# Fewer gate buffers with fences, pooling on VectorE, and coarser groups of side work in a three-layer transformer kernel

## The edit

- Layer B: `zT` has two pairs of buffers instead of four, so pair q writes where pair q - 2 was. Fences follow: all transposes of the memory attention are placed ahead of zB1 (its probabilities now lie in the buffer of pair 1), `ysplit` 1 ahead of zB2, `ysplit` 3 ahead of zB3, and the eviction of zB2 and zB3 waits for that split. The fence of the memory scores ahead of zB2 goes. The attention rounds have lags of 1700 and 1200 instead of 1400 and 1000. The condition that held prep0 of pairs 2 and 3 in their lane until the scores of pair q - 2 are placed is dropped (ScalarE's wait for them stays).
- Layer A: three groups of gate scans become one, and the lag of the step behind them becomes 14000.
- Third layer: the pooling `pw` moves from GpSimd to VectorE, with multiply and subtract fused. `dho` and its `ysplit` come in the same group, two groups fewer; each pooled product and its `ysplit` too.

```diff
-    p.side(1, (), ("gateA0",), lag=5200)
-    p.side(1, (), ("gateA1",), lag=4000)
-    p.side(1, (), ("gateA",), lag=4000)
-    p.side(1, (), ("gateT",), lag=5200)
+    p.side(1, (), ("gateA",))
+    p.side(1, (), ("gateT",), lag=14000)
...
                lambda u: [("silu", f"zB{u[0] // 2}", u[0] % 2)] + ([("ev", "quB3", 3)] if u[0] == B_HEADS - 1 else []),
-               lag=1400, wait=1000)
+               lag=1700, wait=1200)
...
         for n in range(7):
-            p.side(1, [("asc", 2 * q - 3, TT - 1)] if q >= 2 and n == 0 else (), (f"prep{n}", q), lag=4000 if n in (0, 6) else 2600)
+            p.side(1, (), (f"prep{n}", q), lag=4000 if n in (0, 6) else 2600)
...
     latents(1)
+    p.need(("mtp", "B", 3, 3))
     gated("zB1")
     latents(2)
-    p.need(("msc", "B", 3, 3))
+    p.need(("ysplit", "yB", 1))
     gated("zB2")
     latents(3)
+    p.need(("ysplit", "yB", 3))
     gated("zB3")
...
-    for n in range(len(units) + 8):
-        group, after, split = [], [("rtp", "q", 3)] if n == 0 else [], []
+    for n in range(len(units) + 6):
+        group, after = [], [("rtp", "q", 3)] if n == 0 else []
         for parts in closing:
-            if len(parts) > 1:
+            if parts:
                 group += parts.pop(0)
-            elif parts:
-                split += parts.pop(0)
...
-                closing.append([[("dhs", h)], [("dhr", h)], [("dho", h)], [("ysplit", "yC", 4 + h)]])
+                closing.append([[("dhs", h)], [("dhr", h)], [("dho", h), ("ysplit", "yC", 4 + h)]])
...
-        p.side(0, after, *group, *split, lag=2600)
+        p.side(0, after, *group, lag=2600)
...
-        p.side(1, [("gateG", "gC0"), ("nrow", "m2"), ("dsc", g, TT - 1)], ("pp", g), *([("ysplit", "yC", g - 1)] if g else []))
-    p.side(1, (), ("ysplit", "yC", POOL_GROUPS - 1))
+        p.side(1, [("gateG", "gC0"), ("nrow", "m2"), ("dsc", g, TT - 1)], ("pp", g), ("ysplit", "yC", g))
...
-        self.zT = [two[:, 1, 0:2, :], at.take(2, SEQ), two[:, 1, 4:6, :], Layout(self.arena, ARENA - 2048).take(2, SEQ)]
-        mprob_b = two[:, 0, 0:2, :].rearrange("p a b -> p (a b)")
+        self.zT = [at.take(2, SEQ), Layout(self.arena, ARENA - 2048).take(2, SEQ)]
...
-                      "B": [mprob_b[:, n * N_MEM:(n + 1) * N_MEM] for n in range(3)]}
+                      "B": [self.zT[1].rearrange("p a b -> p (a b)")[:, n * N_MEM:(n + 1) * N_MEM] for n in range(3)]}
...
-    if name == "zB2":
-        return [m.full(("msc", "B", MEM_HEADS - 1, TT - 1))]
+    if kind == "zB":
+        return [m.at("y_lo", ("ysplit", "yB", 2 * (q - 2) + 1))] if q >= 2 else []
...
+        elif kind == "pw":                      # vector_program; the GpSimd form is removed
+            g = a[0]
+            w, u = 2 ** (g + 1), v.raw_c[:, g, :]
+            cur, n, width = u, 0, 1
+            dve.wait_ge(*m.evicted("uC", g))
+            dve.wait_ge(*m.full(("rtp", "q", 3)))
+            while width < w:
+                dst = v.rot[:, n % 2, :]
+                dve.settle()
+                tensor(dst[:, width:], cur[:, width:], cur[:, 0:SEQ - width], ALU.add)
+                copy(dst[:, 0:width], cur[:, 0:width])
+                cur, width, n = dst, width * 2, n + 1
+            edge = v.rot[:, 2, 0:16]
+            dve.settle()
+            fused(u[:, 16:], cur[:, 16:], 1.0 / w, ALU.mult, u[:, 16:], ALU.subtract)
+            tensor(edge, cur[:, 0:16], v.late_con("inv_count")[:, 16 * g:16 * g + 16], ALU.mult)
+            dve.settle()
+            tensor(u[:, 0:16], edge, u[:, 0:16], ALU.subtract, *m.at("pooled", step))
```

More of the change, by code:

```diff
@@ L1072, in out_of @@
         if kind == "zB":
-            return self.zT[n][:, j, :]
+            return self.zT[n % 2][:, j, :]
         if kind in ("kC", "uC"):
@@ L1741, in scalar_program @@
             elif src == "yB" and k < 8:
-                x = v.zT[k // 2][:, k % 2, :]
+                x = v.zT[k // 2 % 2][:, k % 2, :]
                 act.wait_ge(*m.emptied(("aval", k)))
@@ L1972, in vector_program @@
     dve.wait_ge(m("dma_cols"), 16)
-    g = v.gate_rows
     for step in plan.order:
@@ L2099, in vector_program @@
             dve.wait_ge(*m.emptied(("nrow", "a")))
-            f, row = v.gate_f[32:36, :], v.row["a"]
+            g, f, row = v.gate_rows, v.gate_f[32:36, :], v.row["a"]
             empty = m(f"empty{place.bank}")
@@ L2109, in vector_program @@
             scalar(g[4], f, 0.0, ALU.min)
-        elif kind == "gateA0":
+        elif kind == "gateA":
+            g = v.gate_rows
             dve.wait_ge(*m.at("g_ln", ("gateP",)))
@@ L2116, in vector_program @@
             dve.op.tensor_tensor_scan(g[6], g[7], g[5], 0.0, ALU.mult, ALU.add).then_inc(dve.tick(), 1)
-        elif kind == "gateA1":
             dve.settle()
@@ L2121, in vector_program @@
             dve.op.tensor_tensor_scan(g[3], g[1], g[1], 0.0, ALU.max, ALU.max).then_inc(dve.tick(), 1)
-        elif kind == "gateA":
             dve.settle()
@@ L2212, in vector_program @@
             elif src == "yB":
-                x = v.szT["B"][:, k - 8, :] if k >= 8 else v.zT[k // 2][:, k % 2, :]
+                x = v.szT["B"][:, k - 8, :] if k >= 8 else v.zT[k // 2 % 2][:, k % 2, :]
             else:
@@ L2327, in vector_program @@
             src, place, empty = bank(step)
-            z = v.zT[h // 2][:, h % 2, :]
+            z = v.zT[h // 2 % 2][:, h % 2, :]
             dve.wait_ge(*m.at("silu", ("silu", f"zB{h // 2}", h % 2)))
@@ L2396, in vector_program @@
             src, place, empty = bank(step)
-            gate = v.gT[:, 4 + h, :]
+            g = v.gT[:, 4 + h, :]
             dve.wait_ge(*m.at("gate_sig", ("gateG", "gC4")))
-            fused(gate, gate, 1.0, ALU.add, src, ALU.mult, empty, place.after)
+            fused(g, g, 1.0, ALU.add, src, ALU.mult, empty, place.after)
+        elif kind == "pw":
[16 more added lines that the diff above has]
+            tensor(u[:, 0:16], edge, u[:, 0:16], ALU.subtract, *m.at("pooled", step))
         elif kind == "pp":
@@ L2460, in gpsimd_program @@
             pool.op.tensor_tensor(total, total, v.square_of(norm, n)[1], ALU.add).then_inc(pool.mark(signal, value), 1)
[L2461 to L2484, removed]
         elif kind == "enter":
```

## The computation

```python
def mla_layer(...):                       # layer B, 8 heads
    q_lat, z, mq, mz = split_cols(h @ w_in, [Q_LORA, B_WIDTH, MEM_WIDTH, MEM_WIDTH])
    ...
    attn = chunk_causal_attention(q, k_sh, v_sh).reshape(bsz, s, B_WIDTH)
    y_b = attn * jax.nn.silu(z)
    y_mem = memory_attention(mq, mz, mk, mv, mq_gain)
    return x + jnp.concatenate([y_b, y_mem], axis=-1) @ w_out

def causal_multiscale_pool(u, w_pool, pool_scale):      # windows 2, 4, 8, 16
    for g, w in enumerate(POOL_WINDOWS):
        xg = ug[:, :, g].astype(jnp.float32)
        c = jnp.cumsum(xg, axis=1)
        lag = jnp.pad(c, ((0, 0), (w, 0), (0, 0)))[:, :S]
        cnt = jnp.minimum(pos + 1, w).astype(jnp.float32)[None, :, None]
        outs.append((c - lag) / cnt - xg)
    y = jnp.einsum('bsgc,gcd->bsgd', jnp.stack(outs, axis=2), w_pool)
```

## The kernel as it stood

| | |
|---|---|
| median of 3 runs | 1609.19 us (1605.89 to 1610.16) |
| the profiled execution | 1605.89 us, span 1604.1 us, mean granted clock 0.993 |
| TensorE (PE) busy | 1552.2 us, 97% |
| VectorE (DVE) busy | 890.2 us, 55% |
| ScalarE (ACT) busy | 705.5 us, 44% |
| GpSimd (POOL) busy | 192.1 us, 12% |
| chain of work that ended last | PE 78%, DVE 9%, ACT 5%, issue 3%, POOL 3%, DMA 2% |

### One profiled run, no edit

How to read it: one execution, slowest core, us unless ns; L and a number is a source line. 1 busy time by engine, 2 the same in 40 slices (tenths; PEclk the granted TensorE clock), 3 DMA queues, 4 the chain that set the end, 5 groups by cost and what they waited for, 6 DMA issues and landing times.

```text
span 1604.1 us, 19197 instructions
## 1 busy us (share of the span) xinstructions
PE 1552.2 (97%) x7128; PEld 1239.7 (77%) x7128; DVE 890.2 (55%) x1775; ACT 705.5 (44%) x1607; POOL 192.1 (12%) x157
## 2 busy tenths in 40 slices
PE   7999999999999999999899999999999999999997
PEld 5887777777897877766478878688777888888886
DVE  6467485656465567556448557664455534444343
ACT  6544353333355666555334444442344333333241
POOL 3202020202120000000014004320001100000001
PEclk9999999999999999999999999999999999999998
DMA  5522122323424222121123321234322333333321
GB/s 191 158 74 72 53 80 66 92 66 118 125 67 143 81 62 61 49 71 42 40 79 120 92 67 55 65 105 120 99 84 79 95 103 93 101 96 93 105 93 65
DMA packets 89068, 141.04 MB, mean 88 GB/s; under 512 B 6416, under 2 KB 36496, under 8 KB 88976
## 3 DMA queue, kind: packets, MB, share of 16 engines
q1 hardware_dynamic: 88256, 139.02, 28.5%
q10 hardware_dynamic: 720, 0.81, 0.1%
HBM read 137.71 MB, written 2.10 MB: 87 GB/s over the span
## 4 chain that ended last, share of the span: by engine, by line
PE 78%; DVE 9%; ACT 5%; issue 3%; POOL 3%; DMA 2%; SPq 0%; POOLq 0%; ACTq 0%; DVEq 0%
PE banks L1242 16%; PE banks L1244 16%; PE banks L1243 16%; PE banks L1247 6%; PE banks L1249 6%; PE banks L1248 6%; PE banks L1205 2%; DVE sb_w_split L1927 2%; DVE sb_arena L1936 2%; ACT sb_junk L1512 2%; PE banks L1420 1%; PE banks L1405 1%; PE banks L1368 1%; ACT sb_w_split L1544 1%; DVE sb_arena L1927 1%
## 5 line engine op out<-in xcount | busy, mean ns | idle before, releaser
L1927 DVE TENSOR_TENSOR sb_w_split<-sb_raw,sb_w_split 128x512 fp32r<-128x512 f32 (+4 forms) x530 | 338.7, 681 | 359.8 <-ACT sb_w_split L1544 359.1
L1544 ACT ACTIVATE sb_w_split<-sb_raw 128x512 fp32r<-128x512 f32 (+4 forms) x530 | 288.2, 592 | 425.3 <-PE banks L1244 309.5
L1242 PE MATMUL banks<-sb_actA,sb_w_split 128*128 128x512 f32 x672 | 275.7, 410 | 0.3 <-ACT sb_arena L1604 0.3
L1244 PE MATMUL banks<-sb_actA,sb_w_split 128*128 128x512 f32 x672 | 262.7, 391 | 0.0
L1243 PE MATMUL banks<-sb_actA,sb_w_split 128*128 128x512 f32 x672 | 261.8, 390 | 0.0
L1242 PE MATMUL banks<-sb_actB,sb_w_split 128*128 128x512 f32 (+1 forms) x640 | 248.8, 389 | 4.2 <-DVE sb_actB L1927 2.2
L1244 PE MATMUL banks<-sb_actB,sb_w_split 128*128 128x512 f32 (+1 forms) x640 | 242.9, 379 | 0.0
L1243 PE MATMUL banks<-sb_actB,sb_w_split 128*128 128x512 f32 (+1 forms) x640 | 242.7, 379 | 0.0
L1247 PE MATMUL banks<-sb_w_split,sb_actA 128*128 128x512 f32 (+1 forms) x384 | 153.5, 400 | 12.6 <-DVE sb_w_split L1927 9.2
L1249 PE MATMUL banks<-sb_w_split,sb_actA 128*128 128x512 f32 (+1 forms) x384 | 149.3, 389 | 0.0
L1248 PE MATMUL banks<-sb_w_split,sb_actA 128*128 128x512 f32 (+1 forms) x384 | 149.0, 388 | 0.0
(11 more groups left out here) (206 smaller groups left out, 2061.4 us busy)
## 6 DMA issues: line engine op xcount, KB each, us to landing
sb_raw<-in_a_w_in SPq DMA_DIRECT2D x66, 256.0 KB, 3.0
sb_raw<-in_w_up SPq DMA_DIRECT2D x32, 512.0 KB, 3.6
sb_raw<-in_w_down SPq DMA_DIRECT2D x32, 512.0 KB, 3.7
sb_raw<-in_w_in SPq DMA_DIRECT2D x24, 512.0 KB, 3.6
sb_raw<-in_mem_w_kv SPq DMA_DIRECT2D x16, 512.0 KB, 3.8
sb_raw<-in_w_ckv SPq DMA_DIRECT2D x16, 512.0 KB, 3.7
sb_raw<-in_a_w_in SPq DMA_DIRECT2D x15, 512.0 KB, 3.8
sb_raw<-in_a_w_out SPq DMA_DIRECT2D x12, 512.0 KB, 3.9
```

The lines of the kernel that those rows point to most:

```text
L1242: pe.op.matmul(out, hi[:, cs], x.hi(k), start=i == 0, stop=False)
L1244: t = pe.op.matmul(out, lo[:, cs], x.hi(k), start=False, stop=last_i)
L1544: act.op.activation(hi[:, cs], raw[:, cs], ACT.Copy).then_inc(act.mark(m("w_hi"), 2 * n + part + 1), 1)
L1927: dve.op.tensor_tensor(out, a, b, op).then_inc(dve.mark(*mark) if mark else dve.tick(), 1)
```

## Expected

TensorE was taken to bound the kernel, busy for 1552 of 1604 us; terms of +5, +2, +2 and +1 us sum to +10 on 1609, giving 1619 us, between 1607 and 1636, slower with 0.67.

## Timing with the edit

New time over old: 1.0062, so slower.

| | before | after |
|---|---|---|
| median, first timing (5 runs each) | 1610.13 us | 1619.46 us (1617.76 to 1620.76) |
| ratio, first timing | | 1.0062, 95% interval 1.0049 to 1.0076 |
| medians and ratio, timed again (12 and 6 runs) | 1610.9 us | 1617.33 us, 1.0045, interval 1.0028 to 1.0062 |
| profiled execution: time, span | 1605.89, 1604.1 us | 1615.26, 1613.5 us |
| mean granted clock of that execution | 0.993 | 0.987 |

What follows compares the result with a forecast made beforehand.

Steps and rivals of the forecast that it cites:

- The fences and slower rounds of the latent attention cost 5 us net.: Layer B, 560 to 840 us: slower attention rounds and fewer gate buffers force rounds ahead; net +5 us, an estimate.
- 8 us of forced waits: Latent attention: six to eight rounds forced ahead without product rows between them, about 1.2 us of wait each.
- the give-back: Latent attention: the three products stand later and cover part of the 11 us tail, giving back 3 us.
- the way to the other side: Fences halve layer B's 11 us tail and VectorE runs without GpSimd's traffic: 1601 us; faster by over 0.3% had 0.14.
- The pooling costs 2 us on a busy VectorE.: Third layer: pooling moved from GpSimd to VectorE, which evicts TensorE's banks and splits its weights; +2 us.
- The 14 us of added work: Pooling: about 30 us leave GpSimd, about 14 us more on VectorE, busy for 26 to 28 of 40 us there.
- The gate scans in one piece cost 2 us.: Near 140 us: scans hold VectorE for some 5 us, where TensorE already has a wait of 3 us; +2 us.
- The merged groups of the differential attention cost 1 us.: Differential attention in the third layer: merged groups cost +1 us, with no mechanism given.

## Looking back

### Why the prediction was right in its total and wrong in its terms

The total was right: 1619 us and slower were predicted, 1619.46 us was measured, and 1617.33 us when timed again. That the cost comes by waits of TensorE was right too. Where they cost was not: of the four terms two were too high, one can't be told from zero, and the smallest, which the prediction gave no mechanism, is the main cause. So the agreement of the total is luck.

1. **"The fences and slower rounds of the latent attention cost 5 us net."** The sum was 8 us of forced waits less 3 us given back in the tail. The waits are there: forced transposes open waits of 2.22 and 1.48 us ahead of zB1, and TensorE's idle time from kvB1 to outB0, the output product of layer B, grew from 2.6 to 9.0 us. But with the whole layer B part alone the kernel took 1612.3 us, 1.0008 times before (0.9998 to 1.0019), about 1 us. The failed step is the give-back: it was put at 3 us, and idle time in outB0 fell by 6.1 us, from 11.8 to 5.7. The gate products that the fences hold back stand over more of the attention rounds, so that the order of work leaves 13 of the rounds' transposes to outB0 instead of 16. With the three fences alone the kernel even became faster, 0.9967 (0.9954 to 0.9981). The prediction had named this as the way to the other side (fences that halve the 11 us tail), and for the fences it was the stronger one. What the lags, the shared buffers and the dropped condition give back of that gain was not taken apart.

2. **"The pooling costs 2 us on a busy VectorE."** The pooling on VectorE alone measured 1.0001 (0.999 to 1.0012): nothing. The 14 us of added work were near right only as a gross figure. The pooling's own instructions take 12.7 us on VectorE, but its busy time grew by 6.7 us (890.2 to 896.9), since its other instructions ran faster once GpSimd was idle beside them. TensorE's waits from 985 to 1062 us came to 3.0 us before and 2.9 us with the pooling moved. The failed step is that more work on a busy VectorE must make TensorE wait more. In 985 to 1020 us, first before, then with the pooling moved:

```profile
L1927 DVE TENSOR_TENSOR sb_w_split<-sb_raw,sb_w_split 128x512 fp32r<-128x512 f32 x6 | 4.7, 822 | 1.6 <-ACT sb_w_split L1544 1.6
L1936 DVE SCALAR_TENSOR_TENSOR sb_small<-sb_small 128x1 f32<-128x1 f32 x5 | 3.4, 678 | 0.2
L1930 DVE TENSOR_SCALAR sb_small<-sb_small 128x2 f32<-128x2 f32 x5 | 3.3, 664 | 0.2
L2371 DVE RECIPROCAL sb_small<-sb_small 128x2 f32<-128x2 f32 x5 | 0.8, 154 | 0.0
```

```profile
L1927 DVE TENSOR_TENSOR sb_w_split<-sb_raw,sb_w_split 128x512 fp32r<-128x512 f32 x8 | 5.1, 683 | 0.0
L1936 DVE SCALAR_TENSOR_TENSOR sb_small<-sb_small 128x1 f32<-128x1 f32 x5 | 1.1, 219 | 0.2
L1930 DVE TENSOR_SCALAR sb_small<-sb_small 128x2 f32<-128x2 f32 x5 | 0.8, 169 | 0.2
L2371 DVE RECIPROCAL sb_small<-sb_small 128x2 f32<-128x2 f32 x5 | 0.8, 153 | 0.0
```

   The tiny instructions on the softmax's path, 128x1 and 128x2, went from 678 and 664 ns to 219 and 169 ns. The Trainium skill, SBUF — State Buffer, section Who interferes with whom, says that VectorE and GpSimd share one pair of SBUF ports and that it is locked and not split; the trace agrees in so far as these means fall with GpSimd's work gone. Not every instruction is touched: the reciprocal takes 154 and 153 ns.

3. **"The gate scans in one piece cost 2 us."** Alone they measured 1.0008 (0.9996 to 1.002), not told from zero. In the trace TensorE's wait only moved, from 3.0 us to 3.5 us one product earlier, and the first product of the next head, qkA1, starts within 0.1 us of before. The failed step is that holding VectorE longer would lengthen TensorE's wait by 2 us; it grew by 0.5.

4. **"The merged groups of the differential attention cost 1 us."** This term is the main cause of the slower kernel, and it was put too low without a reason. The merged groups alone made the kernel 1.0039 times before (1.0025 to 1.0054), 1617.74 us against 1610.9, which is most of the whole change's 1.0045 to 1.0062. Together with the moved pooling they measured 1.0028 (1.0017 to 1.0038). An ysplit (the split of an output tile into high and low part) starts on ScalarE and needs a VectorE result that its own group produces (`dho` or the pooled product). Put into the same group, it makes ScalarE stand still for that result (1.42 us for one of them), and the copy of the last transposed probabilities, which depends on none of this, stands behind. With the merged groups alone TensorE waits 3.13 us for the copy where it did not wait before, and then runs nearly 6 us at 1.2 GHz (granted clock 0.50 from 1034.4 to 1040.2 us): eight matmuls of the attention values take 2.05 us instead of 1.13. The stretch from the product gC0 to outC1, in which this stands, takes 72.1 us instead of 66.4, in an execution that was the slowest of its seven. In two executions of the whole change the wait for the copy is 2.03 us without a drop right behind it, and the stretch takes 69.6 and 69.7 us. Five profiled kernels without the merged groups take 66.4 to 66.9 us for it. The edit merges two pairs, `dho` with its ysplit and the pooled product with its ysplit; how much is due to each is open. The Trainium skill, TensorE: Matmul & The Clock Gate, section Architectural detail: the array is 16× 32×32, not 1× 128×128, says ScalarE's and VectorE's queues are strictly first in, first out. The trace agrees: the transposes that the copy reads began at 1026.7 us, but it starts at 1033.66 us, right behind the instruction ahead of it (1033.57 us).

5. **What was missing altogether: the clock as part of a wait's price.** The prediction priced waits by their length alone. The kernel after was profiled twice. From the start of the product quB1 to that of kvB3 it has waits of 2.22, 1.48, 1.25 and 2.01 us both times, and took 93.0 us in one execution (granted clock 0.95 from 605 to 700 us) and 89.8 us in the other (0.98). So the clock behind the same waits makes a difference of 3.2 us by itself. With 52 transposes that nothing reads put into these waits the stretch took 89.3 us at a clock of 1.00; against 89.8 us that does not show a gain by the transposes.

6. **The total came out by offsetting errors**: some 4 us too much for layer B, 2 us for the pooling and 1 us for the scans, and some 5 us too little for the merged groups. What remains between the sum of the parts and the first timing of the whole, about 0.001 of the time, is inside the intervals and is not explained.

Two traces side by side would have led astray. The profiled execution of before was the fastest of its three, 1605.89 us, and had a span of 1604.1 us at a mean clock of 0.993; over 63 later executions of that kernel the median span was 1609.4 us at 0.989. The difference sits in the drain of layer B, the attention rounds left to outB0. Windows of 720 to 820 us, the profiled execution of before, then the kernel with only the pooling moved, whose layer B is the same work in the same order:

```profile
720.00:820.00 100.00, 88.18 (x373) 59.30 (x372) 53.41 (x120) 43.83 (x108) 7.89 (x5) 0.98 0.15 48
```

```profile
720.00:820.00 100.00, 88.47 (x345) 57.72 (x344) 49.79 (x117) 41.61 (x104) 5.31 (x4) 0.91 0.12 39
```

The granted clock was 0.98 in the one and 0.91 in the other, with 373 against 345 matmuls done; outB0 took 85.9 and 92.2 us. In all four profiled kernels in which layer B was left as before it took 91.6 to 92.3 us. In the kernels with only the pooling or only the scans changed kC, the first product behind layer B, starts at 848.2 and 849.7 us, and at 848.0 us in the kernel after. So the 6.2 us that kC seemed to lose to layer B's change are what the profiled execution of before had won by its clock.

### What to carry to other kernels

Within a group of side work, don't put an operation that starts on one engine with a result of the same group from another engine: give it one group of distance, or it holds up what stands behind it on its own engine. Price a wait of TensorE with the slow matmuls that may follow it, and a tail with the products that can be moved over it: fences that look like stalls can pay for themselves there. Before a stage of two traces is blamed, compare the profiled execution's time with its kernel's median, and time each part of the change alone.

### What the runs showed of the hardware

- **The clock can fall near waits of 1.4 to 3.1 us, but does not near each.** In the kernel after, a wait of 1.43 us that ended at 565.9 us was followed by products of 512 columns every 0.43 us instead of 0.23, at a granted clock of 0.57 from 566 to 570 us; in the kernel before the same wait of 1.42 us, to 567.2 us, was followed by products every 0.23 us. The Trainium skill, TensorE: Matmul & The Clock Gate, section What's actually happening, says that the clock follows how busy TensorE has been and that the monitor runs freely, without regard to where the kernel is; that the same wait is met by a drop in one execution and not in the other agrees with it.
- **The granted clock of a window agrees with the pace of the matmuls.** In the kernel after 12 matmuls fall into 566 to 570 us at a granted clock of 0.57, and in the kernel before 18 into 567 to 571 us at 1.00, behind the same wait; from 1034.4 to 1040.2 us in the kernel with the merged groups alone it is 0.50, where eight matmuls take 2.05 us instead of 1.13.
- **The clock goes with the scatter of one kernel.** Over 63 executions of before the span goes from 1604.5 us at a mean clock of 0.993 to 1614.0 us at 0.985. Over 151 executions of ten kernels, the deviation of a span from its kernel's mean and that of the time at 1.2 GHz (twice the span times one less the clock) go together with a correlation of 0.85.
- **GpSimd's pooling beside them goes with small VectorE instructions that are slower by a factor of three to four** (219 to 678 ns, 169 to 664 ns), and with weight splits of 128x512 that are slower by a fifth (683 to 822 ns). In the kernel before itself the small ones take 220 and 170 ns from 900 to 945 us, ahead of the pooling. Adds of 128x512 that read a bank are not slowed (682 ns beside the pooling, 679 without it).
